# Key weights of two heads in one transfer, and a reordered start, in the prefix of a two-layer decoder

### What does this kernel compute?

```python
xn = rmsnorm(h, g_norm)
proj = xn @ w_in                       # q, k, v, r, glow; D = 2048
logg = log_sigmoid(glow @ w_gate_up + b_gate) / 16
# per head, over tokens:
S = exp(b_last) * S + einsum('sd,se->de', k * exp(b_last - b), v)   # b = cumsum(logg)
o = (q * exp(b)) @ S + intra_chunk_scores @ v
h = h + (rmsnorm(o) * silu(r)) @ w_out
# layer 2: sliding-window attention on a shared K/V, again with gate and residual
```

### Which lines change?

The order of heads becomes 2, 3, 1, 0. One transfer now brings 8 of the 16 k-steps for two neighbouring heads (512 columns) and fills half of wbuf[0] by k-steps; the first pair is loaded at the same point as the first head was, the second pair once the keys of both first heads are made. The products of the first head are made in halves of 8 k-steps around the seventh tile's transposes, the gate products between them. SyncE issues the constants and the main tiles only once the second half of the first pair has landed, the constants behind the second main tile.

```diff
-        HP = (1, 2, 3, 0)
+        HP = (2, 3, 1, 0)
...
+            def PKTP(h, c, k0, k1):
+                c0, n = PCHUNKS[c]
+                for dc in range(2):
+                    wc = 256 * (HP[h] % 2) + dc * 128
+                    b = (0, 1, 4, 5)[2 * c + dc]
+                    if k0 == 0:
+                        take(b, "pkt", h, c, dc)
+                    for k in range(k0, k1):
+                        mm = e.matmul(psum[b][:, 0:n], lhsT=wbuf[0][:, k, wc:wc + 128], rhs=xTp[:, k, c0:c0 + n], start=k == 0, stop=k == 15)
+                    if k1 == 16:
+                        mm.then_inc(*done("pkt", h, c, dc))
+                        freed[b] = ("pkd", h, c, dc)
+
             def PKT(h):
-                e.wait_ge(*at(f"wk{h % 2}", "k", h))
...
+                if h == 2:
+                    e.wait_ge(*at("wk0", "k", 1))
+                    e.wait_ge(*at("wk1", "k", 1))
+                for c in range(2):
+                    PKTP(h, c, 0, 8)
+                    PKTP(h, c, 8, 16)
...
-            for t in range(7):
+            for t in range(6):
                 XTR("p", t, 128, xbp[t])
                 if t == 4:
                     e.wait_ge(*at("wglow",))
                     GLOW("p", 0, xTp)
+
+            e.wait_ge(*at("wk0", "k", 0))
+            PKTP(0, 0, 0, 8)
+            XTR("p", 6, 128, xbp[6])
+            GLOW("p", 1, xTp)
+            PKTP(0, 1, 0, 8)
             e.wait_ge(*at("wgu",))
-            PKT(0)
+            PLG(0, (0,))
+            e.wait_ge(*at("wk1", "k", 0))
+            PKTP(0, 0, 8, 16)
+            PLG(0, (1,))
+            PKTP(0, 1, 8, 16)
...
-            def kload(h):
-                src = w_in_a[:, 1024 + 256 * HP[h]:1280 + 256 * HP[h]].rearrange("(k p) n -> p k n", p=128)
-                off = 256 * (h % 2)
+            def kload(pair):
+                h0 = (2, 0)[pair]
+                src = w_in_a[:, 1024 + 256 * h0:1536 + 256 * h0].rearrange("(k p) n -> p k n", p=128)
                 for kh in range(2):
-                    e.dma_start(out=wbuf[0][:, kh * 8:(kh + 1) * 8, off:off + 256], in_=src[:, kh * 8:(kh + 1) * 8, :]).then_inc(
-                        *dma(f"wk{h % 2}", *(("k", h) if kh else ("first", h))))
+                    e.dma_start(out=wbuf[0][:, kh * 8:(kh + 1) * 8, :], in_=src[:, kh * 8:(kh + 1) * 8, :]).then_inc(*dma(f"wk{kh}", "k", pair))
...
             e.wait_ge(*at(XF["p", 6], "p", 6))
+            vload(0)
+            e.wait_ge(*at("pkt", 1, 1, 1))
             kload(1)
-            vload(0)
-            e.wait_ge(*at("pkt", 0, 1, 1))
-            kload(2)
-            e.wait_ge(*at("pkt", 1, 1, 1))
-            kload(3)
...
-            for n, (dst, src) in enumerate(((maskc, maskc_d), (glac, glac_d), (gonT, gonT_d), (segm, segm_d), (sinkT, sinkT_d), (pmask, pmask_d))):
-                e.dma_start(out=dst[:], in_=src).then_inc(*dma("cst2", "last" if n == 5 else n))
+
+            e.wait_ge(*at("wk1", "k", 0))
             for n, rows, T in MLOADS:
+                if n == 2:
+                    for i, (dst, src) in enumerate(((maskc, maskc_d), (glac, glac_d), (gonT, gonT_d), (segm, segm_d), (sinkT, sinkT_d), (pmask, pmask_d))):
+                        e.dma_start(out=dst[:], in_=src).then_inc(*dma("cst2", "last" if i == 5 else i))
                 ph, u = ("m", n - 2) if n >= 2 else ("p", n + 4)
```

More of the change, by code:

```diff
@@ L395, in PLG @@
                         freed[b] = ("pnle", h, dc, c)
-            def PKT(h):
-                e.wait_ge(*at(f"wk{h % 2}", "k", h))
[L399 to L410, removed]
+            def PKTP(h, c, k0, k1):
[10 more added lines that the diff above has]
+                        freed[b] = ("pkd", h, c, dc)
+            def PKT(h):
+                if h == 2:
[4 more added lines that the diff above has]
+                    PKTP(h, c, 8, 16)
             def PKN(h):
```

### What does the profiler show before the change?

How to read it: one execution, slowest core, us unless ns; L and a number is a source line. 1 busy time by engine, 2 the same in 40 slices (tenths; PEclk the granted TensorE clock), 3 DMA queues, 4 the chain that set the end, 5 groups by cost and what they waited for, 6 DMA issues and landing times.

```text
span 1298.6 us, 23503 instructions; the slowest of 8 cores (1289.0 to 1298.6 us)
## 1 busy us (share of the span) xinstructions
PE 1225.0 (94%) x8506; PEld 656.2 (51%) x8506; DVE 562.9 (43%) x947; ACT 559.5 (43%) x1143; POOL 97.1 (7%) x130
## 2 busy tenths in 40 slices
PE   2689999999999999999997999999999999999995
PEld 2355666554454455445543444456655555554442
DVE  4345543026513632561364555532245444555236
ACT  6364632236615540662352334421146464766222
POOL 1100010000100100010000111200000000000001
PEclk9779999999999999999998999999999999999998
DMA  9967586343845474576429888646544545435868
GB/s 265 177 122 151 122 122 111 37 61 83 163 66 65 109 135 65 84 165 80 63 81 181 175 191 185 147 65 128 69 63 71 87 66 92 66 59 121 154 139 293
DMA packets 114935, 151.88 MB, mean 117 GB/s; under 512 B 5512, under 2 KB 89032, under 8 KB 112600
## 3 DMA queue, kind: packets, MB, share of 16 engines
q0 software_dynamic: 88176, 88.65, 45.3%
q1 hardware_dynamic: 26360, 61.60, 16.4%
q10 hardware_dynamic: 288, 0.14, 0.0%
HBM read 193.58 MB, written 29.10 MB: 171 GB/s over the span
## 4 chain that ended last, share of the span: by engine, by line
PE 89%; DMA 4%; ACT 3%; issue 2%; DVE 1%; DVEq 0%; SPq 0%; POOL 0%; ACTq 0%; POOLq 0%
PE ps L342 28%; PE ps L680 16%; PE ps L512 9%; PE ps L625 7%; PE ps L404 4%; PE ps L431 3%; ACT arena L770 3%; PE ps L715 2%; DMA sb_wbuf<-w_in_a 2%; DMA arena<-xw 2%; PE ps L443 2%; PE ps L355 2%; PE ps L343 2%; PE ps L645 2%; PE ps L693 1%
## 5 line engine op out<-in xcount | busy, mean ns | idle before, releaser
L1094 DVE TENSOR_TENSOR arena<-ps,arena 128x512 f32<-128x512 f32 (+8 forms) x344 | 193.6, 569 | 488.9 <-PE ps L513 151.1
L342 PE MATMUL ps<-sb_wbuf,arena 128*128 128x512 bf16 (+1 forms) x1710 | 388.1, 379 | 0.0
L770 ACT ACTIVATE arena<-arena 128x512 bf16<-128x512 f32 (+9 forms) x363 | 264.2, 752 | 279.8 <-DVE arena L1094 214.9
L770 ACT ACTIVATE arena<-ps 128x512 bf16<-128x512 f32 (+9 forms) x343 | 176.6, 554 | 345.0 <-PE ps L343 105.1
L342 PEld LDWEIGHTS ps<-sb_wbuf,arena 128*128 128x128 bf16 (+1 forms) x1710 | 163.3, 98 | 199.7 <-issue 11.0
L680 PE MATMUL ps<-arena,sb_wbuf 128*128 128x384 bf16 (+1 forms) x1440 | 230.0, 313 | 0.0
L680 PEld LDWEIGHTS ps<-arena,sb_wbuf 128*128 128x128 bf16 x1440 | 138.4, 98 | 83.0 <-issue 12.0
L512 PE MATMUL ps<-arena,sb_wbuf 128*128 128x384 bf16 (+1 forms) x720 | 128.1, 330 | 0.0
L1094 DVE TENSOR_TENSOR arena<-ps,sb_gvec 128x512 bf16<-128x512 bf16 (+4 forms) x142 | 104.9, 777 | 46.2 <-PE ps L356 29.8
L625 PE MATMUL ps<-sb_wbuf,arena 128*128 128x512 bf16 x432 | 101.6, 386 | 0.0
L1094 DVE TENSOR_TENSOR arena<-arena 128x1024 bf16<-128x1024 bf16 (+3 forms) x120 | 72.8, 613 | 62.9 <-ACT arena L770 58.8
(11 more groups left out here) (114 smaller groups left out, 840.3 us busy)
## 6 DMA issues: line engine op xcount, KB each, us to landing
sb_wbuf<-w_in_a POOLq DMA_DIRECT2D x22, 1024.0 KB, 17.8
arena<-xw SPq DMA_DIRECT2D x16, 1024.0 KB, 10.3
sb_wbuf<-w_in_b POOLq DMA_DIRECT2D x16, 1024.0 KB, 15.2
sb_wbuf<-w_in_a POOLq DMA_DIRECT2D x24, 512.0 KB, 19.4
arena<-xw SPq DMA_DIRECT2D x36, 256.0 KB, 7.0
arena<-st_in SPq DMA_DIRECT2D x16, 512.0 KB, 14.7
ssamp<-arena SPq DMA_DIRECT2D x16, 512.0 KB, 2.9
sb_wbuf<-w_out_a POOLq DMA_DIRECT2D x8, 1024.0 KB, 18.3
```

What stands on the lines that cost most here:

```text
L342: e.matmul(psum[b][:T, 0:nco], lhsT=xTt[:, k, c0:c0 + T], rhs=wt[:, k, wc:wc + nco], start=k == 0, stop=False)
L770: return e.activation(out=out, in_=in_, func=func, **kw)
L1094: return e.tensor_tensor(out=out, in0=in0, in1=in1, op=op)
```

### How long did it take before?

| | before |
|---|---|
| median of 3 runs | 1298.75 us (1296.76 to 1339.88) |
| profiled execution | 1300.17 us, span of the slowest core 1298.6 us |
| spans of the 8 cores | 1289.0 to 1298.6 us |
| TensorE busy | 1225.0 us (94%) |
| VectorE, ScalarE busy | 562.9 us (43%), 559.5 us (43%) |
| mean transfer rate | 117 GB/s |

### Faster or slower?

The kernel now needs 0.59% less time.

The changed kernel takes 0.9941 of the time of the kernel before, 95% interval 0.9917 to 0.9965: about 7.7 us of 1299 us. Three of its five executions showed a lower clock on two or four cores of one die, took 1315.83 to 1508.77 us and are left out; the other two took 1291.01 and 1291.13 us.

A forecast was written before the change was run, and what follows sets the result against it. The first 70 us were taken as bound by transfers, not TensorE. With loads held, 3 + 23 + 14 lands the second half at about 41 us; transposes gain 9 us, about 1 may go: 1298.75 - 8 = 1291 us, range 1284 to 1299.

The forecast's parts named there:

- The time, 1291 us, and the direction: Whole kernel: 1291 us, range 1284 to 1299; faster by over 2% 0.03, within 2% 0.95, slower by over 2% 0.02.
- The chain of waits: First 70 us: waits follow the first head's key weights for 27.32 us, from 18.09 to 45.41 us; TensorE idles 5.91 us.
- Products of the first half fill the wait for the last tile.: Before the gate: first-half key products fill that wait, so the last gate product comes at about 50 instead of 59.8.
- 13.7 us of all engines: Converting queue: the pair's 2048 packets, at about 107 ns each, need 13.7 us on 16 engines.
- Landing near 36, and 42 to 43: First key pair, main tiles and constants held back: first half lands near 36 us, second, with some sharing, at 42 to 43.
- the 50 foreseen: First head's last gate product: expected at about 50 us instead of 59.8.
- the 6.30: First head's first 15 products, after the idle stretch: 6.30 us at granted 0.50 clock, where the next 15 take 3.34.
- About 1 us may go: Gate chain: about 1 us of the 9 gained may go, as ScalarE squares the later first main tile before the last exponentials.
- The way to no gain, a late second pair: Second pair, 4 MB, has 28 us from 88.4 to 116 to land; 10 us late would mean about 1300 us.

### Why was the prediction right in its time and only partly in its reasons?

**The main cause.** In the kernel before, loads of main tiles, which TensorE transposes only from 70.9 us on (core 7), shared the transfer engines with the key weights that it was already waiting for. One line that issues the main tiles only after the first head's keys have landed, with nothing else changed, gives 0.9953 of the time (0.9938 to 0.9967), which cannot be told from the whole change's 0.9941 (0.9917 to 0.9965); the whole change without the held loads gives 0.9995 (0.9984 to 1.0006). From 32 to 44 us on core 7 the tokens' queue held 57.7% of the engines' time before, and 7.9% with the main tiles held; the keys' queue rose from 54.3% to 120.2% (packets of one engine overlap) and from 1389 packets to 3045. The Trainium skill, page "DMA: Bandwidth & Descriptors", section "Queues, rings and completion order", says that each engine serves its queues in turn, a packet at a time; shares of 57.7% and 54.3% while both had work fit that, but the trace does not show the order of the packets.

**The time, 1291 us, and the direction.** Right: 1291.0 and 1291.1. The chain of waits led to the right transfer, the held loads were named as what brings it forward, and the gain lasted to the end as forecast, 6.5 us at the first key transposes and 6.8 in the mean span. That the number fits to a tenth is partly luck: the interval allows a gain of 4.5 to 10.8 us, and the forecast counted on halves that turned out to add nothing.

**"Products of the first half fill the wait for the last tile."** This step is what failed: it was to bring the last gate product forward, and it did not. The products do start 3.0 us earlier, at 36.8 us instead of 39.8, but the last gate products, which set the rest, start at 52.0 with pair and halves and at 51.9 in the kernel before with only the main tiles and constants held (means of 8 cores). The early start is used up on the way: with the halves the seventh tile's transposes, 1.4 us, and a wait of 2.16 us for VectorE's copy of them lie between the first products and the gate products; with whole products behind the seventh tile, products that need the first four tiles only fill that wait. On four cores TensorE also runs at a granted 0.83 of its clock from 40 to 50 us.

The prediction priced the pair (13.7 us of all engines) and never priced the single head beside it. With the main tiles and constants held, from 33 to 38 us the converting queue has the transfer engines almost to itself on every core. It moves 1260 packets of 512 B in these 5 us with one head per transfer, and 730 of 1 KB with the pair (means of 8 cores). By these rates 2048 packets of one head need 8.1 us, those of the pair 14.0: the pair is cheaper than two heads and 6 us dearer for the first. The whole of one head had landed by 37.5 us, hardly later than the first half of the pair. With the pair and without the halves, first products started at 44.5 us and the gain was gone, 0.9990 (0.9981 to 1.0000). The halves repair what the pair costs, and up to the first key transposes the two together add nothing: these start at 61.3 us with both and at 60.6 with the holds alone. The main part then starts 0.6 us earlier with both: in these traces the products of the first two heads' decayed keys with the tokens take some 14 us on one core with the whole change, and on six with the holds alone. Why is open, and the intervals of the times overlap.

**Landing near 36, and 42 to 43.** Near: the first half had landed at 36.9 (core 7), the second at 44.1 on the mean (44.8 on core 4). The later second half held up no product: after the first one TensorE waited for key weights on no core. It did release the first main tile later. That the last gate products came at 52.0, and not at the 50 foreseen, is due to the transposes, the wait of 2.16 us and the clock just named; the prediction does not show how it came to 50.

**A term left out: the clock.** When the main tiles alone were held, the last gate products moved by 7.0 us on the mean of 8 cores. 5.6 us of it are the earlier start of the first product (45.7 to 40.1). The other 1.4 are the first 15 products and the last of their group, which ran partly at half clock before: on core 7 the 15 took 6.30 us after an idle stretch, at a granted 0.50 in the window from 40 to 50 us, and 3.70 us without one. The prediction had seen the 6.30 and gave it no place of its own in the sum.

**"About 1 us may go" to the late first main tile.** Right in size: from the last gate products to the key transposes it took 9.3 us on average, against 8.7 before, and up to 10.5 on core 4, where the tile landed at 55.4. Moving its square behind the exponentials started the transposes 1.9 us earlier and the time did not improve (0.9958, 0.9943 to 0.9974): TensorE needs that same tile right after, and the rest went where the clock fell on some cores.

**The way to no gain, a late second pair.** It did not happen: up to the start of the main part TensorE waited for key weights only ahead of the first product, 1.7 us at most.

### What carries over to other kernels?

When an engine waits for a transfer, ask first what else is on the transfer engines in that time and whether it is needed yet: holding back early prefetches until the urgent load has landed was worth as much as holding them back and rebuilding the load. Before a load is widened to make it efficient, price what its first consumer waits for, not the total. When work is moved ahead to fill one wait, ask what filled the next wait until then. An idle wait ahead of TensorE can cost more than its length: here the products behind it ran at half clock in part, 1.4 us on top of 5.6; put both into the sum.

### What did the runs show of the hardware that was not expected?

- For these converting loads, halving the packets from 1 KB to 512 B in the destination costs little in bytes: with almost nothing else on the engines, 0.64 MB against 0.73 MB moved in the 5 us from 33 to 38 us (means of 8 cores), 13% less. The Trainium skill, page "DMA: Bandwidth & Descriptors", section "Specifications", gives 512 B as the least size for line rate; here packets twice that size still moved 15% more, and no run shows what the line rate of these loads is.
- The constants, hundreds of small packets, matter little: held alone they gave 0.9984 (0.9973 to 0.9995), against 0.9953 for the main tiles, loads of 1 MB.
